# Recurrence of a hybrid mixer: one call instead of two for the outputs of a pair of heads

### What does this kernel compute?

```
decay = exp(cum_t[i] - cum_t[j])  where j <= i, else 0
y     = (scores * decay) @ v  +  (q @ s) * exp(cum)
s     = s * exp(last) + k^T (v * exp(last - cum_t))
y_ssm = y(forward) + y(backward) + d_skip * xs
```

### Which lines change?

The two calls that make the outputs of the pair before, chunks 0 to 2 ahead of decay 3 and chunks 3 and 4 behind it, become one call for all five chunks ahead of decay 3. The same instructions are issued. Decay 3 now stands behind five chunks instead of three, and decay 4 follows decay 3 at once. pe_out itself is as before: for chunk 0 it waits for the weights of the pair, for its additions and for the PSUM tile to be free, and at chunk 4 it raises tp_full. The last pair's outputs, inside pe_z, keep their two calls back to back.

```diff
@@ in pe_ssd
                     pe_states(pe, p)
                     pe_decay(pe, p, 2)
                 if 0 < p < PAIRS:
-                    pe_out(pe, p - 1, (0, 1, 2))
+                    pe_out(pe, p - 1, range(NCH))
                 if p < PAIRS:
                     pe_decay(pe, p, 3)
-                if 0 < p < PAIRS:
-                    pe_out(pe, p - 1, (3, 4))
-                if p < PAIRS:
                     pe_decay(pe, p, 4)
                     pe_inter(pe, p)
```

### What does the profiler show before the change?

The page is one execution under the profiler, slowest core; times in us unless marked ns, Lnnn a source line. Parts: engine busy times, 40 slices in busy tenths (PEclk is TensorE's granted clock), DMA queues, the critical chain, the costliest instruction groups (busy, mean ns, idle before and its releaser), DMA issues.

```text
span 1931.4 us, 33161 instructions
## 1 busy us (share of the span) xinstructions
PE 1883.2 (98%) x13269; PEld 1797.8 (93%) x13269; DVE 1311.8 (68%) x2135; ACT 861.1 (45%) x1465; POOL 99.8 (5%) x93
## 2 busy tenths in 40 slices
PE   7999999999998999999999999899999999999999
PEld 4998899999988999999999999866699999999999
DVE  5555956666777688788888877766546853663663
ACT  4645742222435366234335445555535541441551
POOL 0000000000010000000000026411100000000000
PEclk9999999999999999999999999999999999999999
DMA  8221013444322233433443333100023222222222
GB/s 314 88 69 44 18 61 132 137 146 150 98 82 71 83 109 120 142 114 112 143 132 117 101 102 99 39 12 1 1 62 102 87 76 68 74 68 85 76 68 74
DMA packets 57386, 177.53 MB, mean 92 GB/s; under 512 B 7616, under 2 KB 9536, under 8 KB 57152
## 3 DMA queue, kind: packets, MB, share of 16 engines
q1 hardware_dynamic: 55152, 172.17, 27.2%
q10 hardware_dynamic: 2128, 3.93, 0.8%
HBM read 170.05 MB, written 4.46 MB: 90 GB/s over the span
## 4 chain that ended last, share of the span: by engine, by line
PE 86%; DVE 8%; ACT 3%; issue 2%; DMA 1%; SPq 0%; DVEq 0%; ACTq 0%
PE ps L392 75%; PE ps L2277 2%; PE ps L2262 2%; PE ps L982 1%; DVE w_lo L378 1%; DVE PT L2395 1%; DVE x L997 1%; PE ps L2225 1%; PE ps L2224 1%; ACT w_hi L370 1%; DMA modw<-in_w_modA 1%; ACT yv L1873 0%; PE ps L1421 0%; PE ps L2285 0%; DVE Sr L1901 0%
## 5 line engine op out<-in xcount | busy, mean ns | idle before, releaser
L370 ACT ACTIVATE w_hi<-raw 128x1024 fp32r<-128x1024 f32 (+1 forms) x221 | 230.4, 1043 | 590.8 <-PE ps L392 590.5
L378 DVE TENSOR_TENSOR w_lo<-raw,w_hi 128x1024 fp32r<-128x1024 f32 (+1 forms) x221 | 275.6, 1247 | 301.5 <-ACT w_hi L370 300.7
L392 PE MATMUL ps<-h_hi,w_hi 128*128 128x320 f32 x1392 | 322.3, 313 | 8.6 <-DVE w_lo L378 3.1
L392 PE MATMUL ps<-h_lo,w_hi 128*128 128x320 f32 x1392 | 318.2, 310 | 2.8 <-DVE h_lo L785 1.6
L392 PE MATMUL ps<-h_hi,w_lo 128*128 128x320 f32 x1392 | 317.5, 309 | 0.0
L392 PEld LDWEIGHTS ps<-h_hi,w_hi 128*128 128x128 f32 x1392 | 231.3, 188 | 14.9 <-DVE w_lo L378 5.0
L392 PEld LDWEIGHTS ps<-h_lo,w_hi 128*128 128x128 f32 x1392 | 233.0, 188 | 4.1 <-DVE h_lo L785 2.5
L392 PEld LDWEIGHTS ps<-h_hi,w_lo 128*128 128x128 f32 x1392 | 233.0, 188 | 0.0
L392 PE MATMUL ps<-ya_hi,w_hi 128*128 128x320 f32 (+1 forms) x896 | 207.4, 313 | 0.0
L392 PE MATMUL ps<-ya_hi,w_lo 128*128 128x320 f32 (+1 forms) x896 | 204.9, 310 | 0.0
L392 PE MATMUL ps<-ya_lo,w_hi 128*128 128x320 f32 x896 | 203.8, 309 | 0.0
(11 more groups left out here) (311 smaller groups left out, 2975.4 us busy)
## 6 DMA issues: line engine op xcount, KB each, us to landing
raw<-in_ffn_up SPq DMA_DIRECT2D x88, 512.0 KB, 3.5
raw<-in_hyb_in SPq DMA_DIRECT2D x49, 512.0 KB, 4.0
mrawB<-in_w_modB SPq DMA_DIRECT2D x48, 512.0 KB, 4.4
mrawA<-in_w_modB SPq DMA_DIRECT2D x64, 256.0 KB, 2.7
raw<-in_ffn_down SPq DMA_DIRECT2D x32, 448.0 KB, 3.3
raw<-in_hyb_out SPq DMA_DIRECT2D x16, 512.0 KB, 4.1
raw<-in_ffn_down SPq DMA_DIRECT2D x16, 512.0 KB, 3.5
modw<-in_w_modA SPq DMA_DIRECT2D x12, 512.0 KB, 12.7
```

The lines of the kernel that those rows point to most:

```text
L370: act.activation(w_hi[:, i % 2, 0:n], raw[:, b % RAW, 0:n], ACT.Copy).then_inc(S("w_hi"), 1)
L378: eng.tensor_tensor(w_lo[:, i % 2, 0:n], raw[:, b % RAW, 0:n], w_hi[:, i % 2, 0:n].bitcast(F32), SUB).then_inc(S("w_lo"), 1)
L392: last = pe.matmul(pj(f, c1 - c0)[:, hh, :], w[:, i % 2, k * 128:(k + 1) * 128], v[:, k, c0:c1], start=(k == 0 and n == 0), stop=(k == s.K ...
```

### How fast was the old version?

| | |
|---|---|
| median of three runs | 1933.05 us (1932.51 to 1933.94) |
| the profiled execution, its own time | 1933.16 us |
| its span, first to last instruction | 1931.4 us |
| TensorE busy | 1883.2 us, 98% of the span |
| VectorE, ScalarE busy | 1311.8 us, 861.1 us |
| mean granted clock of TensorE | 0.995 |

### What was expected?

VectorE was taken to set the pace in pairs 3 to 6, while pairs 1 and 7 wait for ScalarE's exponential 4. Terms +0.82 + 0.27 + 1.77 + 0.88 - 0.29 = +3.45 us give 1936.5 us, range 1934.4 to 1938.3.

### What happened to the run time?

New time over old: 1.0021, so close to no change.

The changed kernel takes 1938.03 us (median of ten runs, 1936.33 to 1939.07); the kernel before took 1934.11 in ten runs beside it (1932.21 to 1935.33). The ratio is 1.0021, with an interval of 1.0012 to 1.0029: slower by 3.9 us, with 2.3 to 5.6 inside the interval. The forecast was +3.45.

What follows compares the result with a forecast made beforehand.

Steps and rivals of the forecast that it cites:

- the clock's rival: Longer turns thin TensorE's work and its clock falls once more, costing 1.7 us: 1938.2 us; chance 0.05.
- the prediction's line of 3.9: Whole kernel: a change under 0.2%, 3.9 us, is about what a measurement can't tell from none.
- Decay 3 later by 0.88: TensorE, each pair: two more chunks at 0.44 us each put decay 3 0.88 us later.
- From decay 3 to exponential 3, 0.77: Pair 4: exponential 3 on ScalarE starts 0.77 us after decay 3 on TensorE.
- From exponential 3 to exponential 4, 1.69: ScalarE, pair 4: copy and exponential 4 follow exponential 3 without a gap, so exponential 4 moves by the same 0.88 us.
- Worth nothing: Pairs 3 to 6: decay 4 earlier by 0.54 us gains nothing, as q times state waits 0.60 us for VectorE.
- It buys nothing: Outputs complete about a microsecond sooner gain nothing, as ScalarE's copy stands behind exponential 3.
- The cover of 0.41 and the rest that comes through: Pairs 3 to 6: VectorE's 0.41 us cover is used up; +0.47 us in three pairs, +0.36 in pair 6.
- Pairs 1 and 2: Pair 1 delays VectorE by 0.82 us; TensorE's late start absorbs part, and the delay stands at 1.09 after pair 2.
- Pair 7 and z: Pair 7 adds 0.88 us as VectorE waits already; z waits for the last exponential and starts 3.45 us later.
- The saved pauses are worth nothing: TensorE around decays 3 and 4: two pauses go, 0.54 us less, with no gain in pairs 3 to 6.
- The rival in which TensorE sets the pace: TensorE's order from outputs to q times state decides; saved pauses give 3.8 us, 1929.3 us; chance 0.06.

Runs made afterwards that it cites:

- run with four chunks: Against the kernel before: four output chunks ahead of decay 3 and one behind, instead of three and two; ratio 1.0011, stretch from first outputs to z 65.05 us.
- copy first: Against the changed kernel: on ScalarE the copy of the outputs moved ahead of exponential 3; ratio to the kernel before 1.0001, stretch 65.21 us.
- the kernel before, again: The unchanged kernel run once more without an edit for a second profile; stretch from first outputs to z 64.61 us.
- decay 3 first: Against the kernel before: all five output chunks in one call behind decay 3, ahead of decay 4; ratio 1.0003.
- decays together: Against the kernel before: TensorE runs decay 3, five chunks, decay 4; ScalarE runs exponentials 3 and 4 ahead of copy and skip term; ratio 1.0011.

### Why was the prediction right?

The mechanism held, but for two small gains that were put at nothing. The median lies 1.5 us over the forecast one: 1.06 of it because the kernel before had 1934.11 in ten runs where three had given 1933.05, and 0.47 because the difference was 3.92 and not 3.45. By the profiles, which leave the start and the rest out, it was 3.05 to 3.09, a little under the forecast. The median is outside the inner range, 1935.6 to 1937.4, and close to the number of the clock's rival, 1938.2. That is chance: TensorE's clock in the recurrence did not fall (see below). Nor do the 3.92 us say on which side of the prediction's line of 3.9 the change lies, since 2.3 to 5.6 are inside the interval.

- *Decay 3 later by 0.88:* 2.36 - 1.49 = 0.87 us. The price of two more chunks, taken from the pitch of the first three, was right.
- *From decay 3 to exponential 3, 0.77:* 225.75 - 224.97 = 0.78.
- *From exponential 3 to exponential 4, 1.69 in the earlier trace rows:* this is the term that was mis-sized. It took 227.34 - 225.75 = 1.59. The prediction moved the old distance as a block. But in the kernel before exponential 4 starts 223.54 - 222.77 = 0.77 us after the load of decay 4, as exponential 3 does after that of decay 3, and so in all seven pairs (0.77 or 0.78). It came as soon as decay 4 allowed, though its row has no mark. After the change it starts 227.34 - 225.31 = 2.03 us after that load, and ScalarE's own order sets it: 1.01 us from exponential 3 to the copy (1.04 before) and 0.58 from there to exponential 4 (0.65 before). So the 0.07 fits the earlier decay 4, which the two saved pauses give, and the 0.03 the earlier outputs; no run takes the two apart. "Worth nothing" and "It buys nothing" were wrong by this 0.1 us a pair.
- *The cover of 0.41 and the rest that comes through:* the turn became 10.28 to 10.29, not 10.35; +0.40 instead of +0.47 in three pairs and +0.28 instead of +0.36 in pair 6, together 1.48 where 1.77 was forecast. The run with four chunks shows the cover used up to 0.07 us by one chunk, so its size was read rightly.
- *Pairs 1 and 2:* turns 1 and 2 grew by 0.23 and 0.82, forecast 0.24 and 0.85. That TensorE's late start in pair 2 absorbs part of pair 1's delay was right.
- *Pair 7 and z:* from the last call's outputs to z it took 259.41 - 253.47 = 5.94 us, against 254.79 - 249.37 = 5.42: +0.52, forecast +0.59. z does wait for the exponential.
- *Sum:* 0.23 + 0.82 + 1.48 + 0.52 = 3.05, forecast 3.45.
- *The saved pauses are worth nothing:* beyond the 0.07 us above that is so. They went, and TensorE waits 0.35 us more for VectorE at q times state. Pair 7 had no such wait in the kernel before either, which the prediction overlooked (it names only the first pairs); there z now waits 0.81 us for the exponential. The rival in which TensorE sets the pace is refuted by the same rows, and by "copy first", where the same order on TensorE gives 9.88.
- *The clock:* 1.00 from 190 to 262 us in both profiles; the longer turns did not bring a fall there.
- *ScalarE's idle time before exponential 3* was forecast at 1.2 us and is 1.6. The forecast added the 0.88 to the old 0.32 and forgot that the outputs themselves start 0.40 later in every turn, while ScalarE's earlier work does not.

### What carries over to other kernels?

What counted here was not how the instructions were grouped but who waits for the one behind them: moving 0.88 us of work ahead of a small product cost 0.40 us a turn on an engine two steps away, and the same work moved behind that product cost nothing. To price such a move, follow the queue behind the moved work to the engine that sets the pace, measure the gap between the arrival of its input there and the use of it, and let only the rest come through. Where a distance in the trace contains a wait, split it into work and wait before it is moved as a block.

### What did the runs show that was not expected?

The time of a whole run spreads far more than the recurrence does. In ten profiles the first outputs started between 189.31 us ("copy first") and 193.00 (the kernel before, again), two kernels with the same code up to there; only "decay 3 first" and "decays together" have part of their edit ahead of that mark. The start goes with the clock. In the first 40 us the granted clock was 0.83 in the four profiles with the latest starts (192.12 to 193.00) and 0.87 to 0.96 in the others; from 174 to 190 us it was 1.00 in "copy first" alone and 0.79 to 0.89 in the others. And the granted clock fell in some executions, in a part that no edit touches, where it was 1.00 in others. From 540 to 580 us it was 1.00 in seven of ten profiles. The same stretch in "decay 3 first" (columns as in the earlier trace rows) and two slices of it:

```profile
540.00:580.00 40.00, 38.25 (x309) 33.58 (x307) 26.25 (x63) 13.69 (x28) 8.07 (x3) 0.87 0.16 56
```

```profile
560.00:564.00 4.00, 4.00 (x22) 3.33 (x24) 0.00 (x0) 0.00 (x0) 0.00 (x0) 0.50 0.00 0
564.00:568.00 4.00, 4.00 (x30) 3.33 (x30) 0.40 (x2) 1.13 (x2) 1.04 (x1) 0.50 0.02 4
```

These 8 us TensorE ran at 0.50, 1.2 GHz; by slices of 1 us the whole fall reaches from 558 to 568, some 10 us. From 552 to 556 us it had been busy for 3.58 us of 4; in the kernel before for 3.59, and there the same two slices show 1.00, 2.4 GHz, and 47 and 49 matmuls instead of 22 and 30. "Copy first" had the same fall, and "decays together" a shorter one (0.96 over the 40 us). From z to the end these three took 1681.0, 1681.0 and 1678.8 us, the other seven 1675.0 to 1676.6. So with one such fall this part was at least 4.4 us longer, more than the whole change's 3.05.

Two of the three have a shorter recurrence than the kernel before, "copy first" a longer one. Whether they meet such a fall more often can be read from the granted clock over the whole span, which is known for every run. "Decay 3 first" and "copy first" have medians of 0.994 and 0.995 in eleven runs, the kernel before beside them 0.995: no sign of it. The executions that were profiled, of 1937.40 and 1937.27 us, were far from their medians of 1935.16 and 1934.74. "Decays together" has 0.992 (0.992 to 0.994 in eleven runs), the kernel before beside it 0.994 (0.993 to 0.997 in 21). Two thousandths of 1931 us are some 4 us of full clock, as an estimate for work that TensorE paces; that is enough to use up the microsecond won and the 1.7 us by which its median is higher. So there the lower clock is no accident of one profile. Why it is lower, and where in the other ten runs, stays open, since only one of them was profiled.
